# The row of maxima of an mLSTM step: read back from memory as a broadcast, in place of two small TensorE products

## The chip, the core and the metric

The kernel runs on one core of a Trainium2 chip. Its engines work at the same time and meet through semaphores: TensorE (PE, products), VectorE (DVE), ScalarE (ACT), GpSimd (POOL), and SyncE (SP), which only issues DMAs here. SBUF is the core's working memory (128 partitions), PSUM the memory that TensorE writes its products to, DRAM the chip's main memory. The metric is the device time of one execution in microseconds (us).

## The reference, cut to what matters

One inference step of a streaming encoder layer: LN0, a combined projection, two groups of heads (4 of mLSTM matrix memory, 4 of retention, each 128 wide), an output projection, and a retrieval of single-neuron experts. There are 1024 prompt tokens and 8 sample sequences of 16 tokens, together 9 blocks of 128 tokens. The change touches the mLSTM heads. For one block of L tokens, with q, k, v, the input gate `ig` and the logarithm `lf` of the forget gate:

```python
b = jnp.cumsum(lf, axis=-1)
a = ig - b
M = jnp.maximum(m[..., None], lax.cummax(a, axis=2))
dmat = jnp.exp(jnp.where(causal, a[..., None, :] - M[..., :, None], -jnp.inf))
s = jnp.einsum("bhtd,bhsd->bhts", q, k) * dmat
num = inter[..., None] * jnp.einsum("bhtd,bhde->bhte", q, C) + jnp.einsum("bhts,bhse->bhte", s, v)
h = num / jnp.maximum(jnp.abs(den), jnp.exp(-(b + M)))[..., None]
C_new = decay[..., None, None] * C + jnp.einsum("bhsd,bhse->bhde", kw, v)
```

`M` has one value per token and head. In the kernel the scores lie with the token s on partitions and the token t along the row, so `dmat` needs the row -M[t], the same on all 128 partitions, plus a causal mask, as the argument of one exponential whose per-partition bias is a[s].

## The kernel before

The program is a list of phases with a barrier of all engines between them. `modulation_phase` and `norm_gate_phase` (lines 275 to 679) make the modulation rows, the normed input h (transposed and split into a high and a low part, `hT_hi` and `hT_lo`) and all gate values, among them the tile `nM` = -M for all 9 blocks and 4 heads ([128 tokens, 9, 4]). `heads_phase` (line 682) computes the heads; later phases do the output projection and the experts, and take most of the time.

The second block of `norm_gate_phase` (lines 538 to 679) makes the gate values. At its end SP stores two small tiles (L573, L574) and waits for them, DVE splits the first head's weights (L364, 8 instructions), and PE ends with modulation products. All engines then meet at the barrier.

`heads_phase` walks 72 steps in a fixed order: 8 heads (0 to 3 mLSTM, 4 to 7 retention) by 9 blocks; step n is head n // 9, block n % 9, and block 8 is the sample block. Each engine has its own loop over the steps, written out by hand:

- PE, step n (L864 to L873): `project` makes the 24 products of step n+1 (128x512, bank `z`) in pieces (15, 3, 3 and 3), and between them stand the small products of step n: `queries` (two transposes, L821), `maxima` (L824), `scores` (L835) and, last, `results` (L839: `xo_ps`, `kv_ps`, `in_ps`). `results(n)` waits for the memory C of step n-1 (`c_ready`) and for the weighted scores `pm` of step n (`p_ready`). So PE is never more than one projection ahead of the results. PE waits in `project(n)` also until z of step n-2 was taken.
- DVE (L1007 to L1012): `middle(n)` (two weight splits in some steps, then `pm`, L967), `prepare(n+1)` (takes z into `zc`, L927, then makes `dg`, L948, and the weighted keys `kw`, L953), `close(n)` (numerator and denominator, C, L988, and the output row tile `y_r`, L1004). `y_r` has two buffers, so L1004 of step n waits for the store of step n-2.
- ACT: copies q and k (L886), makes `dm` = exp of the row plus mask (L889), the gate values, and `xo` (L903); in blocks 2 to 5 it makes the high part of the next head's weights (L358).
- SP: at the start of each head it issues the load of the next head's weights (L348, 2 MB), their bias rows (L350), the sample memories `Cs` (L754, 512 KB) and, for mLSTM heads, the normaliser column of `Cs` (L757, 1024 elements of 4 bytes); then for each step it waits for `y_r` and stores it to `y_d` (L763, 64 KB).
- POOL: stores the memories after blocks 7 and 8 of each head (L777 to L786), partly as single elements of 4 bytes (L779, 128 of them; L786, 1024).

`maxima` runs for the 36 mLSTM steps. DVE makes `dg`, the identity times -M[t] per partition; PE multiplies a tile of ones by it, which puts the row -M[t] on all partitions, and adds the mask by a second product, identity times mask, in the same bank.

Of the kernel before, what the change touches and what calls it, by code (L numbers as in the profile page):

```python
# [13 lines left out]
P = 128  # L14
# [7 lines left out]
H = 4  # L22
# [112 lines left out]
def build(nc, a, o):  # L135

    with ExitStack() as top:
# [3 lines left out]
        def dram(name, shape):  # L141
            return nc.dram_tensor(name, shape, F32).ap()
# [8 lines left out]
        gath_d = dram("gath_d", [NG * P, D])  # L151
        y_d = dram("y_d", [NTOK, 2 * H, DH])

        weight_d = dram("weight_d", [NK, NK, TD])
# [9 lines left out]
        with ExitStack() as mid:  # L164
            cst_mix.append(mid.enter_context(nc.sbuf_tensor("cst_mix", [P, NKEEP - NLATE], F32)))
            cT = mid.enter_context(nc.sbuf_tensor("cT", [P, KC, 9], F32))
            hstat = mid.enter_context(nc.sbuf_tensor("hstat", [P, NB, 2 * H, 2], F32))
            hgc = mid.enter_context(nc.sbuf_tensor("hgc", [P, KC], F32))
            W = mid.enter_context(nc.sbuf_tensor("W", [P, KC, 4 * DH], F32))
            W_parts = [mid.enter_context(nc.sbuf_tensor(name, [P, KC, 4 * DH], F32R)) for name in ("Whi0", "Wlo0")]  # L170
            with semaphores(nc) as sem:
                with ExitStack() as ctx:
                    mix = Mix(nc, ctx, sem, W, W_parts, hgc)
                    with ExitStack() as first:
                        wa = first.enter_context(nc.sbuf_tensor("wa", [P, 2, KC, WCOL], F32))
                        rows = [first.enter_context(nc.sbuf_tensor(name, [9, 2, WCOL], F32)) for name in ("b9", "mod")]
                        md = Modulation(nc, a, sem, mod_d, wa, cT, rows)
                        modulation_phase(nc, a, sem, md, cT, cst, cst_mix[0], ones)
                        norm_gate_phase(nc, a, o, sem, mod_d, ones, const, mix, md)
                    heads_phase(nc, a, o, sem, ones, const, mix, y_d, hstat)  # L180
                output_phase(nc, a, sem, mod_d, x1_d, h2_d, y_d, hstat, const, md, mix)
# [203 lines left out]

def norm_gate_phase(nc, a, o, sem, mod_d, ones, const, mix, md):
    m_p, m_s = o[4], o[8]
    ident = const("ident")
    hT_hi, hT_lo, tab, G, decS = mix.hT_hi, mix.hT_lo, mix.tab, mix.G, mix.decS
    with ExitStack() as ctx:  # L390
# [147 lines left out]
        with ExitStack() as c2:  # L538
# [29 lines left out]
            def _(sp):  # L568
# [5 lines left out]
                sp.dma_start(m_s[0], mnew[0:P:SLEN, 1, :]).then_inc(m_stored, 16)  # L574
                sp.wait_ge(m_stored, 32)

# [104 lines left out]

def heads_phase(nc, a, o, sem, ones, const, mix, y_d, hstat):
    _, _, C_p, n_p, _, S_p, C_s, n_s, _, S_s = o
# [7 lines left out]
    with ExitStack() as c2:  # L691
# [5 lines left out]
        for parts, name in ((mix.Whi, "Whi1"), (mix.Wlo, "Wlo1")):  # L697
# [7 lines left out]
        kw = sb2("kw", [P, 2, DH])  # L705
        dg = sb2("dg", [P, P])
        dm = sb2("dm", [P, P])
# [10 lines left out]
        z_done, z_taken, z_ready = sem("c_z"), sem("c_zt"), sem("c_zr")  # L718
        qk_done, qk_copied, diag_ready, mrow_done, dm_ready = (sem("c_qk"), sem("c_qkc"), sem("c_dg"), sem("c_mr"),
                                                             sem("c_dm"))  # L720
        s_done, p_ready, num_done, inter_ready, c_ready = (
# [22 lines left out]
        @block.sync  # L744
        def _(sp):
            for hd in range(2 * H):
                hh, grp, h = hd % 2, hd // H, hd % H
# [12 lines left out]
                for b in range(NB):  # L760
                    n = NB * hd + b
                    sp.wait_ge(y_ready, n + 1)
                    sp.dma_start(y_d[b * P:(b + 1) * P, hd, :], yr[:, n % 2, :]).then_inc(y_st[n % 2], 16)  # L763
# [28 lines left out]
        def _(pe):  # L792
# [30 lines left out]

            def maxima(n):  # L824
                hd, b = STEPS[n]
                sample = b == SB
                if n and STEPS[n - 1][1] == SB:
                    pe.wait_ge(c_ready, n)
                if hd // H == 0:
                    pe.wait_ge(diag_ready, n + 1)  # L830
                    pe.matmul(m_ps[:, 0, :], ones[:, :], dg[:, :], start=True, stop=False)
                    pe.matmul(m_ps[:, 0, :], ident, const("mask_st", P if sample else 0, P),
                              start=False, stop=True).then_inc(mrow_done, 1)

            def scores(n):  # L835
                pe.wait_ge(qk_copied, n + 1)
                pe.matmul(s_ps[:, 0, :], qT[:, 1, :], qT[:, 0, :], start=True, stop=True).then_inc(s_done, 1)
# [27 lines left out]
            for n in range(len(STEPS)):  # L865
                project(n + 1, 0, 5)
                queries(n)
                project(n + 1, 5, 6)
                maxima(n)
                project(n + 1, 6, 7)  # L870
                scores(n)
# [4 lines left out]
        def _(act):  # L876
            act.wait_ge(zeroed, 3)
            for n, (hd, b) in enumerate(STEPS):
# [8 lines left out]
                if not grp:  # L887
                    act.wait_ge(mrow_done, n + 1)
                    act.activation(dm[:, :], m_ps[:, 0, :], ACT.Exp, bias=G["a"][:, b, h:h + 1]).then_inc(dm_ready, 1)  # L889
                if n >= 2:  # L890
# [20 lines left out]
        def _(dve):  # L911
# [3 lines left out]
            def prepare(n):  # L915
# [30 lines left out]
                else:  # L946
                    wend = G["wend"][:, b, h:h + 1]
                    dve.tensor_scalar(dg[:, :], ident, G["nM"][:, b, h:h + 1], None, ALU.mult).then_inc(diag_ready, 1)  # L948
                if sample:
# [1086 lines left out]
```

## Time and profile before

| | |
|---|---|
| time, median of 3 runs (lowest to highest) | 3515.1 us (3512.96 to 3517.96) |
| the profiled execution: its time, its span | 3517.75 us, 3516.0 us |
| PE busy, share of the span | 3084.8 us, 88% |
| DVE / ACT / POOL busy | 84% / 30% / 53% |
| heads phase | from 196.3 to about 738 us of the span |
| mLSTM steps in it | the first 36, to 493 us |

The span runs from the first instruction to the last; the execution's own time is 1.75 us longer. The busy shares are over the whole program and say little about the heads phase, which has a different limit from the expert phase. The clock of TensorE has two levels, 2.4 and 1.2 GHz; in the profile PEclk 1.00 is the upper and 0.50 the lower. Times of rows are microseconds from the start of the span.

### The profile page before, as it was taken

What the parts mean: (1) busy time and instruction counts of PE and PEld (TensorE: products, weight loads), DVE (VectorE), ACT (ScalarE), POOL (GpSimd) and SP (SyncE); (2) the same over time, 40 slices, a digit from 0 to 9 for tenths busy, and PEclk for the clock granted to TensorE, in tenths of its full rate; (3) what the DMA queues carried; (4) which work ended last, traced back from release to release, by engine and by line L of the source; (5) the groups of instructions that cost most, each with busy time, mean ns of one, the idle gap of its engine ahead of it and who ended that gap; (6) DMA issues with size and microseconds to landing.
All of it is one profiled execution on the core that took longest, in us unless ns stands there. A gap on an engine that the chain in (4) does not pass through costs nothing. (4 is left out here: it accounts for less than half of the span.)

```text
span 3516.0 us, 48471 instructions
## 1 busy us (share of the span) xinstructions
PE 3084.8 (88%) x17621; PEld 2703.4 (77%) x17621; DVE 2945.5 (84%) x6040; ACT 1037.7 (30%) x2118; POOL 1873.9 (53%) x1657
## 2 busy tenths in 40 slices
PE   6799999979688978649999999999999999999991
PEld 2368878857688978638988888888898888898880
DVE  3545566658399999969999999999999999999986
ACT  1122222232057777722222222222222222222220
POOL 0000000000068988957777777777777777777740
PEclk7799999989898999769999999999999999999995
DMA  6413421244404442499999999999999999999964
GB/s 214 155 39 49 82 55 51 85 147 165 152 22 94 103 104 63 88 321 385 387 389 370 375 399 391 383 373 372 387 384 384 382 374 374 395 394 377 371 261 155
DMA packets 431544, 883.35 MB, mean 251 GB/s; under 512 B 196594, under 2 KB 218482, under 8 KB 429898
## 3 DMA queue, kind: packets, MB, share of 16 engines
q0 software_dynamic: 153392, 556.05, 41.3%
q1 hardware_dynamic: 277914, 324.20, 28.9%
q8 instruction: 140, 2.29, 0.3%
q14 instruction: 98, 0.80, 0.1%
HBM read 812.27 MB, written 67.87 MB: 250 GB/s over the span
## 5 line engine op out<-in xcount | busy, mean ns | idle before, releaser
L1697 POOL DMA_INDIRECT arena<-in_expert_u,experts x512 | 698.4, 1364 | 254.0 <-issue 128.0
L1697 POOL DMA_INDIRECT arena<-in_expert_v,experts x512 | 689.1, 1346 | 260.3 <-DVE arena L1826 135.4
L1826 DVE SCALAR_TENSOR_TENSOR arena<-arena,wgt 128x1024 f32<-128x1024 f32 x508 | 650.7, 1281 | 27.5 <-DMA arena<-in_expert_v,experts 4.0
L1817 DVE CUSTOM_DVE_ANT_1 arena<-arena,h2T 128x1024 f32<-128x1024 f32 x512 | 608.6, 1216 | 19.9 <-DMA arena<-in_expert_u,experts 18.9
L1456 POOL TENSOR_SCALAR hotJ<-cst,pickT 128x128 f32<-128x128 f32 x560 | 446.7, 815 | 142.6 <-ACT pickT L1429 97.7
L1713 PE MATMUL a<-h2T_hi,uhi 128*128 128x320 f32 x2048 | 345.5, 311 | 53.3 <-DVE ulo L1832 53.3
L1735 PE MATMUL v<-vhi,whi 128*128 128x512 f32 x768 | 306.3, 399 | 77.4 <-DVE vlo L1840 68.3
L1713 PEld LDWEIGHTS a<-h2T_hi,uhi 128*128 128x128 f32 x2048 | 315.6, 189 | 59.8 <-DVE ulo L1832 54.9
L1713 PE MATMUL a<-h2T_lo,uhi 128*128 128x320 f32 x2048 | 344.4, 311 | 0.0
L1713 PE MATMUL a<-h2T_hi,ulo 128*128 128x320 f32 x2048 | 342.5, 309 | 0.0
L1713 PEld LDWEIGHTS a<-h2T_lo,uhi 128*128 128x128 f32 x2048 | 313.6, 189 | 0.0
L1713 PEld LDWEIGHTS a<-h2T_hi,ulo 128*128 128x128 f32 x2048 | 311.5, 188 | 0.0
L1735 PE MATMUL v<-vlo,whi 128*128 128x512 f32 x768 | 301.9, 393 | 0.0
L1735 PE MATMUL v<-vhi,wlo 128*128 128x512 f32 x768 | 301.3, 392 | 0.0
L1788 ACT ACTIVATE whi<-w 128x640 fp32r<-128x640 f32 x128 | 94.8, 740 | 676.3 <-DVE w L1847 621.1
L1347 PE MATMUL q<-h2T,wq 128*128 128x128 f32 x2304 | 288.0, 281 | 6.7 <-DMA wq<-in_w_pq 4.3
L1347 PEld LDWEIGHTS q<-h2T,wq 128*128 128x128 f32 x2304 | 277.8, 198 | 7.5 <-issue 4.7
L1783 ACT ACTIVATE w<-a 128x320 f32<-128x320 f32 x256 | 110.1, 432 | 568.8 <-PE a L1713 567.8
L1387 PE MATMUL w<-hotI,hotJ 128*128 128x128 f32 x1280 | 190.3, 298 | 85.0 <-ACT hotI L1419 66.5
L807 PE MATMUL z<-Whi,hT_hi 128*128 128x512 f32 x576 | 250.0, 434 | 6.8 <-POOL zc L772 6.8
L777 POOL DMA_DIRECT2D out<-C x8 | 4.5, 565 | 460.1 <-DVE C L988 460.1
L1387 PEld LDWEIGHTS w<-hotI,hotJ 128*128 128x128 f32 x1280 | 173.9, 211 | 90.3 <-issue 58.7
(312 smaller groups left out, 5967.6 us busy)
## 6 DMA issues: line engine op xcount, KB each, us to landing
ub<-in_expert_uT SPq DMA_DIRECT2D x128, 512.0 KB, 7.0
arena<-in_expert_v SPq DMA_DIRECT2D x128, 512.0 KB, 8.2
weight_d<-arena SPq DMA_DIRECT2D x10, 4096.0 KB, 21.1
arena<-weight_d SPq DMA_DIRECT2D x128, 320.0 KB, 6.4
wa<-in_w_ada SPq DMA_DIRECT2D x10, 2048.0 KB
W<-in_w_heads SPq DMA_DIRECT2D x8, 2048.0 KB, 15.4
wq<-in_w_pq SPq DMA_DIRECT2D x4, 2048.0 KB, 17.2
arena<-in_expert_u,experts POOLq DMA_INDIRECT x512, 8.0
```

The costliest lines, as they stand in the source:

```text
L777: pool.dma_start((S_p if grp else C_p)[0, 0, h, :, :], C[:, hh, 0:DH]).then_inc(stored[hh], 16)
L807: mm = pe.matmul(flat(zps[n % 2]), x[:, k, cols], w[hd % 2][:, k, :], start=(k == 0 and i == 0), stop=(k == KC - 1 and i == 2))
L1347: mm = pe.matmul(qps[hc // 4 % 2][:, hc % 4, :], wq[:, k, hc * P:(hc + 1) * P], h2T[:, k, slot * P:(slot + 1) * P], start=(k == 0), stop=( ...
L1387: mm = pe.matmul(wps[n % 2][:, t, :], hotJ[:, n % NH, t, :], hotI[:, n % NH, t, :], start=True, stop=True)
L1456: ins = pool.tensor_scalar(hotJ[:, n % NH, t, :], iota, pickT[:, n // QUADS % NPT, 1, at + t:at + t + 1], None, ALU.is_equal)
L1697: pool.indirect_dma_start(ring[:, r, :], None, table, bass.IndirectOffsetOnAxis(experts[:, gb, k % SLOTS:k % SLOTS + 1], 0)).then_inc(land ...
L1713: mm = pe.matmul(aps[c][:, :], u[:, n % 2, k, :], h[:, k, cols], start=(i == 0 and k == 0), stop=(i == 2 and k == KC - 1))
L1735: mm = pe.matmul(out, x[:, w_slot(n), t * P:(t + 1) * P], v[:, q, h * 512:(h + 1) * 512], start=(first and q == 0 and i == 0), stop=(q == ...
L1783: act.activation(w[:, n % 2, c * HT:(c + 1) * HT], aps[c][:, :], ACT.Gelu).then_inc(gelu_done, 1)
L1788: act.activation(whi[:, w_slot(n), :], w[:, n % 2, :], ACT.Copy).then_inc(w_hi, 1)
L1817: dve.tensor_tensor_reduce(u, u, h2, 1.0, 0.0, ALU.mult, ALU.add, dots[:, k:k + 1]).then_inc(used, 1)
L1826: dve.scalar_tensor_tensor(dst, src, wk, dst, ALU.mult, ALU.add).then_inc(used, 1)
```

## The change

Four DMAs at the end of `norm_gate_phase` write `nM` to a new tensor `nm_d` in DRAM, [4 heads, 9 blocks, 128 tokens]: one DMA for a head, with 128 x 9 single elements of 4 bytes. SP waits for them before the barrier. In `heads_phase` SP loads, for each mLSTM step, the 128 values of `nm_d[hd, b]` into one of three buffers `mr`, each partition the same 512 bytes. The loads of steps 0 and 1 stand at the head of SP's queue, that of step n+2 ahead of the wait for `y_r` of step n. DVE waits for the row and adds the mask (`mk`), in place of making `dg`. ACT's exponential reads `mk` from SBUF, in place of `m_ps` from PSUM. `maxima` and its two products are gone; its wait for C after a sample block now stands at `scores`.

```diff
+                for h in range(H):
+                    sp.dma_start(nm_d[h].rearrange("b t -> t b"), G["nM"][:, :, h], allow_slow_non_contiguous=True
+                                 ).then_inc(m_stored, 16)
+                sp.wait_ge(m_stored, 16 * (2 + H))
...
+            def load_row(n):
+                if n < H * NB:
+                    hd, b = STEPS[n]
+                    sp.dma_start(mr[:, n % NM, :], nm_d[hd, b].partition_broadcast(P)).then_inc(mr_in[n % NM], 16)
+
+            load_row(0)
+            load_row(1)
             for hd in range(2 * H):
...
                 for b in range(NB):
                     n = NB * hd + b
+                    load_row(n + 2)
                     sp.wait_ge(y_ready, n + 1)
...
-            def maxima(n):
-                hd, b = STEPS[n]
-                sample = b == SB
+            def scores(n):
                 if n and STEPS[n - 1][1] == SB:
                     pe.wait_ge(c_ready, n)
-                if hd // H == 0:
-                    pe.wait_ge(diag_ready, n + 1)
-                    pe.matmul(m_ps[:, 0, :], ones[:, :], dg[:, :], start=True, stop=False)
-                    pe.matmul(m_ps[:, 0, :], ident, const("mask_st", P if sample else 0, P),
-                              start=False, stop=True).then_inc(mrow_done, 1)
...
-                    act.wait_ge(mrow_done, n + 1)
-                    act.activation(dm[:, :], m_ps[:, 0, :], ACT.Exp, bias=G["a"][:, b, h:h + 1]).then_inc(dm_ready, 1)
+                    act.wait_ge(mask_ready, n + 1)
+                    act.activation(dm[:, :], mk[:, :], ACT.Exp, bias=G["a"][:, b, h:h + 1]).then_inc(dm_ready, 1)
...
-                    dve.tensor_scalar(dg[:, :], ident, G["nM"][:, b, h:h + 1], None, ALU.mult).then_inc(diag_ready, 1)
+                    dve.wait_ge(mr_in[n % NM], 16 * (n // NM + 1))
+                    dve.tensor_tensor(mk[:, :], mr[:, n % NM, :], const("mask_st", P * sample, P), ALU.add
+                                      ).then_inc(mask_ready, 1)
```

The order on SP at the start of head 1, before (`y_d` is the store of a step's output row tile, and x9 stands for the nine steps of the head):

```order
54 L749 DMA hgc<-in_hg_cols 128x8
55 L348 DMA W<-in_w_heads 128x4096 [waits c_wlo]
56 L350 DMA bh<-in_b_heads 128x512
57 L754 DMA Cs<-in_state_mlstm_C 128x8x128
58 L757 DMA Cs<-in_state_mlstm_n 128x8x1
59 L763 DMA y_d<-y_r 128x128 [waits c_yr] x9
```

And SP there in the changed kernel (`mr` is the broadcast row):

```order
73 L762 DMA hgc<-in_hg_cols 128x8
74 L349 DMA W<-in_w_heads 128x4096 [waits c_wlo]
75 L351 DMA bh<-in_b_heads 128x512
76 L767 DMA Cs<-in_state_mlstm_C 128x8x128
77 L770 DMA Cs<-in_state_mlstm_n 128x8x1
78 L755 DMA mr<-nm_d 128x128
79 L777 DMA y_d<-y_r 128x128 [waits c_yr]
80 L755 DMA mr<-nm_d 128x128
81 L777 DMA y_d<-y_r 128x128 [waits c_yr]
```

The row in line 78 is that of step 11 (the head's third), the store in line 79 that of step 9 (its first). A row load stands ahead of every store.

DVE in the changed kernel, from `pm` of step 10 (line 306) through `prepare(11)` (307 to 309) into `close(10)`:

```order
306 L972 SCALAR_TENSOR_TENSOR pm<-s_ps,dm 128x128 [waits c_dm,c_s]
307 L930 TENSOR_TENSOR zc<-z,bh 128x512 [waits c_z]
308 L952 TENSOR_TENSOR mk<-mr,cst_mix 128x128 [waits c_mr2,c_zt]
309 L958 TENSOR_SCALAR kw<-zc,g_wend 128x128
310 L985 TENSOR_TENSOR nm<-in_ps,xo 128x129 [waits c_int]
311 L986 SCALAR_TENSOR_TENSOR rd<-nm 128x1 [waits order_0]
```

Where line 308 stands now, `dg<-cst,g_nM` stood before, with no wait for a DMA. The rest of the order is as before.

PE in a step of head 0, before, from `queries` to `scores`:

```order
120 L821 MATMUL qk_ps<-cst,zc 128x128 [waits c_zt]
121 L821 MATMUL qk_ps<-cst,zc 128x128
122 L807 MATMUL z<-Whi,hT_hi 128x512
123 L807 MATMUL z<-Wlo,hT_hi 128x512
124 L807 MATMUL z<-Whi,hT_lo 128x512
125 L831 MATMUL m_ps<-dg,ones 128x128 [waits c_dg]
126 L832 MATMUL m_ps<-cst_mix,cst 128x128
127 L807 MATMUL z<-Whi,hT_hi 128x512
128 L807 MATMUL z<-Wlo,hT_hi 128x512
129 L807 MATMUL z<-Whi,hT_lo 128x512
130 L837 MATMUL s_ps<-qT 128x128 [waits c_qkc]
```

The same piece in the changed kernel:

```order
120 L835 MATMUL qk_ps<-cst,zc 128x128 [waits c_zt]
121 L835 MATMUL qk_ps<-cst,zc 128x128
122 L821 MATMUL z<-Whi,hT_hi 128x512
123 L821 MATMUL z<-Wlo,hT_hi 128x512
124 L821 MATMUL z<-Whi,hT_lo 128x512
125 L821 MATMUL z<-Whi,hT_hi 128x512
126 L821 MATMUL z<-Wlo,hT_hi 128x512
127 L821 MATMUL z<-Whi,hT_lo 128x512
128 L842 MATMUL s_ps<-qT 128x128 [waits c_qkc]
```

Two products went; six products of the projection now stand between the transposes and the scores.

## Rows read from the trace of the kernel before

**Rows 1.** Busy time by stretch: us, then each engine's busy time (instructions), PEclk, DMA share, GB/s.
```profile
340.00:410.00 70.00, 67.48 (x361) 56.70 (x361) 40.08 (x136) 19.35 (x62) 3.00 (x5) 1.00 0.33 59
410.00:482.00 72.00, 69.04 (x362) 58.02 (x361) 40.01 (x135) 19.49 (x63) 2.88 (x5) 0.98 0.31 57
```
**Rows 2.** Timeline of PE, step 20: start, duration, engine, line, operation.
```profile
371.47 0.40 PE L807 MATMUL z<-Wlo,hT_hi 128*128 128x512 f32 x1
371.70 0.40 PE L807 MATMUL z<-Whi,hT_lo 128*128 128x512 f32 x1
371.94 0.38 PE L831 MATMUL m_ps<-dg,ones 128*128 128x128 f32 x2
...
372.61 0.39 PE L807 MATMUL z<-Wlo,hT_hi 128*128 128x512 f32 x1
```
**Rows 3.** One line of the kernel (L948): duration ns min/median/max.
```profile
L948 DVE TENSOR_SCALAR dg<-cst,g_nM x36: 285/287/290, 206.5 to 478.3; 128x128 f32<-128x128 f32 x36
```
**Rows 4.** Timeline of DVE in a retention step.
```profile
485.66 0.28 DVE L938 TENSOR_TENSOR rt<-zc,tab 128x128 f32<-128x128 f32 x1
```
**Rows 5.** Timeline of SP, head 1: the store of its first step.
```profile
298.66 3.17 SPq L763 DMA_DIRECT2D y_d<-y_r  x1
```
**Rows 6.** Timeline of SP, start of head 2.
```profile
351.57 0.43 SPq L348 DMA_DIRECT2D W<-in_w_heads  x1
...
359.59 13.56 SPq L763 DMA_DIRECT2D y_d<-y_r  x1
```
**Rows 7.** DMA issues at 298.5 to 299.2: KB each, median us to landing.
```profile
y_d<-y_r SPq DMA_DIRECT2D x1, 64.0 KB, 5.5
```
**Rows 8.** DMA issues at 359 to 360.
```profile
y_d<-y_r SPq DMA_DIRECT2D x1, 64.0 KB, 15.9
```
**Rows 9.** DMA issues from 195 to 740.
```profile
y_d<-y_r SPq DMA_DIRECT2D x71, 64.0 KB, 1.6
...
out<-C POOLq DMA_DIRECT2D x4, 0.5 KB, 7.3
out<-Cs POOLq DMA_DIRECT2D x4, 4.0 KB, 18.7
```
**Rows 10.** Waits from 197 to 490: us in total, times, longest.
```profile
DVE y_r L1004 <- DMA y_d<-y_r: 17.3, 3, 6.5
```
**Rows 11.** Timeline of DVE, steps 19 to 21 of head 2; idle before in brackets.
```profile
360.76 0.29 DVE L948 TENSOR_SCALAR dg<-cst,g_nM 128x128 f32<-128x128 f32 x1
...
363.24 0.35 DVE L1004 SCALAR_TENSOR_TENSOR y_r<-hs,hstat,gt 128x128 f32<-128x128 f32 x1
...
367.84 0.29 DVE L948 TENSOR_SCALAR dg<-cst,g_nM 128x128 f32<-128x128 f32 x1
...
375.58 0.35 DVE L1004 SCALAR_TENSOR_TENSOR y_r<-hs,hstat,gt 128x128 f32<-128x128 f32 x1 [5.29 <-DMA y_d<-y_r]
```
**Rows 12.** Timeline of PE, head 2: results of step 20, projection after results of 21.
```profile
366.91 0.38 PE L848 MATMUL xo_ps<-C,qT 128*128 128x129 f32 x2
...
377.64 0.48 PE L807 MATMUL z<-Whi,hT_hi 128*128 128x512 f32 x1
```
**Rows 13.** Timeline of PE, head 1, as the clock is low; idle before in brackets.
```profile
302.81 0.79 PE L837 MATMUL s_ps<-qT 128*128 128x128 f32 x2 [3.42 <-ACT qT L886]
...
307.57 0.63 PE L807 MATMUL z<-Whi,hT_lo 128*128 128x512 f32 x1
308.00 0.63 PE L807 MATMUL z<-Whi,hT_hi 128*128 128x512 f32 x1
```
**Rows 14.** Busy time by stretch, as in rows 1, in head 1.
```profile
308.00:310.00 2.00, 2.00 (x9) 1.63 (x8) 1.82 (x8) 0.36 (x1) 0.00 (x0) 0.82 0.00 0
```
**Rows 15.** Timeline of SP, end of the gate phase and start of the heads.
```profile
179.11 0.72 SPq L574 DMA_DIRECT2D out<-mnew  x1
196.27 0.33 SPq L348 DMA_DIRECT2D W<-in_w_heads  x1
...
197.93 3.13 SPq L757 DMA_DIRECT2D Cs<-in_state_mlstm_n  x1
```

More of the change, by code:

```diff
@@ L152, in build @@
         y_d = dram("y_d", [NTOK, 2 * H, DH])
+        nm_d = dram("nm_d", [H, NB, P])
         weight_d = dram("weight_d", [NK, NK, TD])
@@ L178, in build @@
                         modulation_phase(nc, a, sem, md, cT, cst, cst_mix[0], ones)
-                        norm_gate_phase(nc, a, o, sem, mod_d, ones, const, mix, md)
-                    heads_phase(nc, a, o, sem, ones, const, mix, y_d, hstat)
+                        norm_gate_phase(nc, a, o, sem, mod_d, ones, const, mix, md, nm_d)
+                    heads_phase(nc, a, o, sem, const, mix, y_d, hstat, nm_d)
                 output_phase(nc, a, sem, mod_d, x1_d, h2_d, y_d, hstat, const, md, mix)
@@ L383, in mixer_banks, with norm_gate_phase @@
     return zps, qk_ps, m_ps, s_ps, in_ps, xo_ps, kv_ps
-def norm_gate_phase(nc, a, o, sem, mod_d, ones, const, mix, md):
+def norm_gate_phase(nc, a, o, sem, mod_d, ones, const, mix, md, nm_d):
     m_p, m_s = o[4], o[8]
@@ L574, in _ @@
                 sp.dma_start(m_s[0], mnew[0:P:SLEN, 1, :]).then_inc(m_stored, 16)
-                sp.wait_ge(m_stored, 32)
+                for h in range(H):
+                    sp.dma_start(nm_d[h].rearrange("b t -> t b"), G["nM"][:, :, h], allow_slow_non_contiguous=True
+                                 ).then_inc(m_stored, 16)
+                sp.wait_ge(m_stored, 16 * (2 + H))
             @block.tensor
@@ L679, in _, with heads_phase @@
                     mix.split_lo(dve, 0, k)
-def heads_phase(nc, a, o, sem, ones, const, mix, y_d, hstat):
+def heads_phase(nc, a, o, sem, const, mix, y_d, hstat, nm_d):
     _, _, C_p, n_p, _, S_p, C_s, n_s, _, S_s = o
@@ L705, in heads_phase @@
         kw = sb2("kw", [P, 2, DH])
-        dg = sb2("dg", [P, P])
+        NM = 3
+        mr_in = [sem(f"c_mr{i}") for i in range(NM)]
+        mr, mk = sb2("mr", [P, NM, P]), sb2("mk", [P, P])
         dm = sb2("dm", [P, P])
@@ L718, in heads_phase @@
         z_done, z_taken, z_ready = sem("c_z"), sem("c_zt"), sem("c_zr")
-        qk_done, qk_copied, diag_ready, mrow_done, dm_ready = (sem("c_qk"), sem("c_qkc"), sem("c_dg"), sem("c_mr"),
-                                                             sem("c_dm"))
+        qk_done, qk_copied, mask_ready, dm_ready = (sem("c_qk"), sem("c_qkc"), sem("c_mk"),
+                                                   sem("c_dm"))
         s_done, p_ready, num_done, inter_ready, c_ready = (
@@ L822, in queries @@
                 mm.then_inc(qk_done, 1)
-            def maxima(n):
-                hd, b = STEPS[n]
-                sample = b == SB
+            def scores(n):
                 if n and STEPS[n - 1][1] == SB:
                     pe.wait_ge(c_ready, n)
-                if hd // H == 0:
-                    pe.wait_ge(diag_ready, n + 1)
-                    pe.matmul(m_ps[:, 0, :], ones[:, :], dg[:, :], start=True, stop=False)
-                    pe.matmul(m_ps[:, 0, :], ident, const("mask_st", P if sample else 0, P),
-                              start=False, stop=True).then_inc(mrow_done, 1)
-            def scores(n):
                 pe.wait_ge(qk_copied, n + 1)
@@ L867, in _ @@
                 queries(n)
-                project(n + 1, 5, 6)
-                maxima(n)
-                project(n + 1, 6, 7)
+                project(n + 1, 5, 7)
                 scores(n)
```

## The prediction, made before the changed kernel was run

> **What bounds the kernel now.** I read the busy time by stretch first. In the mLSTM stretch of heads 2 and 3 PE is busy 67.5 of 70 us and DVE 40 [rows 1]: PE sets the pace there. The reader is to see both that and the missing 2.5 us. The step length comes from DVE's timeline: `dg` of one step at 360.76, of the next at 367.84, so 7.08 us a step [rows 11]. Then the waits: in this stretch DVE waits three times, 17.3 us together, for a store of `y_r` before it may write that buffer again [rows 10]. SP's and DVE's timelines show where: at the start of a head. For head 2 the weights' load is issued at 351.57, the store of the head's first output tile at 359.59, and that store lands 15.9 us later, at 375.5 [rows 6, 8], though a store of 64 KB lands in 1.6 us as a median [rows 9]. It is queued behind 2.8 MB of weights and memories. DVE gets on at 375.58 [rows 11] and PE can start its next projection at 377.64 [rows 12]. In head 1 the store leaves SP only at 298.66, since SP sits on the issues ahead of it, and lands 5.5 us later, at 304.2 [rows 5, 7]. So at each head start something small waits in a long queue, and the change puts a new small thing, which is needed sooner, into that same queue.
>
> **The change part by part.**
>
> *The two products go.* From the last projection product before them (371.70) to the second one behind them (372.61) are 0.91 us [rows 2]. Two projection products alone would take two slots of 0.23 us (371.47 to 371.70, rows 2). The pair therefore costs 0.45 us of PE a step. Where PE sets the pace a step shrinks from 7.08 to 6.63 us, and 36 steps would give 16.2 us, if nothing else waited. No other engine bounds the step: DVE needs 40 of 72 us.
>
> *DVE's instruction is exchanged.* `dg` takes 287 ns [rows 3]; a sum of two 128x128 tiles in SBUF has a near row in the rotary products, 0.28 us [rows 4]. Nothing changes, and DVE has slack. ACT's exponential reads SBUF instead of PSUM; ACT is busy 19 of 70 us [rows 1]. Both count as 0. The wait for C after a sample block moves behind three more projection products; it can only be covered better.
>
> *Head 0.* Its rows 0 and 1 are ahead of the weights in the queue, and row 2 has two steps to arrive while no stores of an earlier head fill the queues (no `y_r` wait occurs there: all three are in heads 1 to 3). 9 steps x 0.45 = -4.05 us.
>
> *Heads 1 to 3: the row of the third step is late.* SP's order shows the load of the third step's row right behind the weights, the bias, `Cs` and its column, and right ahead of the store of the first step. So it is issued when that store was (298.66 and 359.59) and, in the same queue, should land when that store did: about 304.2 and 375.5 [rows 5 to 8]. Of head 2: DVE wants it where `dg` of step 20 stood, at 360.76 [rows 11], 14.7 us too early. Behind the waiting instruction on DVE stand `kw`, `close(19)`, which makes C and the output, and `pm` of step 20; PE's `results(20)`, which it reached at 366.91 [rows 12], needs C and `pm`. Before, DVE waited only in `close(20)`, a step further on. When the row lands, DVE needs from `mk` to the end of `y_r` the 2.83 us from 360.76 to 363.24 plus 0.35 [rows 11], then 0.3 for `pm`; PE then does `in_ps` (some 0.4 at the low clock) and starts the next projection. That is 375.58 + 2.83 + 0.3 + 0.5 = 379.2, where before it was 377.64: 1.5 us later, and with one whole step more still to do (the projection then started is that of step 22; before it was that of step 23). The old wait for the store is gone, since the store has landed too. Six mLSTM steps of the head follow, each 0.45 shorter; what the first three gained is lost in the wait. Per head: 7.08 + 1.5 - 6 x 0.45 = +5.9 us, and for three heads +17.7 us. I take heads 1 and 3 as head 2. The lower end, no late row, is -2.25 a head (five steps' gain behind the old wait).
>
> A page of the Trainium skill speaks against this. "DMA: Bandwidth & Descriptors", section "Anatomy of one DMA, SWDGE (gpsimd) path", fits a DMA as about 2.0 us plus its bytes over 436 GB/s (for GpSimd's path; here it is SP's), an estimate of 2.15 us for a row of 64 KB. By that rule the row of head 2 would be there at 361.8 and cost PE nothing. The trace agrees with it for a store into an empty queue and not at a head's start.
>
> *The clock.* PE will stand still from about 366 to 378, in each of the three heads. In head 1 it stood 3.4 us, came back at 302.81, and projection products then came every 0.43 us [rows 13] until the clock rose inside 308 to 310 (mean 0.82, so at 308.7) [rows 14]: 5.9 us at the lower level, 1.2 GHz. In that time it does 0.23/0.43 of the work: 2.7 us lost. Head 2 has none of this now (1.00, rows 1): +2.7. Head 1 pays 1.0 of it already (the 2.1 us from its projection's restart at 306.6, half lost): +1.7. Head 3 has 0.98 over 72 us [rows 1], so 2.9 us at the lower level, 1.3 lost: +1.4. Together +5.8 us; from 0 (the clock doesn't fall further) to 9.
>
> *The four stores of nM.* SP is free at 179.83 [rows 15]. The nearest issue is the load of 1024 elements of 4 bytes into an empty queue, 3.13 us [rows 15]; 1152 elements are 3.5 us, and four of them end at 193.9. If the last lands as a 64 KB store does (1.6, rows 9), that is 195.5, before the heads phase's first issue at 196.27: cost 0, hidden by PE's modulation products and DVE's weight splits. But single elements land slowly: 128 of them take 7.3 us [rows 9], 5.7 more than 64 KB in pieces of 512 bytes. Four such, one behind the other: 179.8 + 1.6 + 4 x 5.7 = 204.2, which is 8 us past the end of the block. The other end is the store of 1024 elements, 18.7 us [rows 9], though that one goes behind 512 KB: four are 74.8, to 254.6, +58. I take +8, since the time grows far less than the number of elements (8 times as many, 18.7 for 7.3, with another store ahead). All engines wait for it at the barrier.
>
> *Sum.* -4.05 + 17.7 + 5.8 + 8 = +27.4 us. Against the profiled execution, 3517.75 us, that is 3545.2; its span plus 1.75. The profiled execution is 2.65 us above the median of the runs, so the forecast for the median is 3515.1 + 27.4 = 3542.5 us, slower by 0.8%.
>
> **The rivals.**
>
> *A: only head 1 is late.* A row needs about 2.15 us from its issue, whatever is ahead. Head 2's is then in time (361.8; PE needs it by about 363.8, since `results(20)` wants `pm` at about 367), and so is head 3's; head 1's is issued at 298.66, so it lands at 300.8, 3.4 us earlier than I take it: +5.9 - 3.4 + 1.7 = +4.2. Heads 2 and 3 keep the old wait: -4.5. With head 0 and the stores of nM: -4.05 + 4.2 - 4.5 + 8 = +3.7, 3518.8 us. For it: a row is a read from DRAM and not a store. Against it: the queue is the same, and the store right behind took 15.9 us. Chance 0.06.
>
> *B: no row is late, faster.* The place is the third step of heads 1 to 3; it decides at 4.2 us from issue to landing (359.6 to 363.8), and in head 1 also needs SP not to sit on the issues until 298.66. Then -4.05 - 3 x 2.25 = -10.8: 3504.3 us if the stores of nM are hidden, 3512.3 if they cost 8. For it: 24 of 36 steps are bound by PE beyond doubt. Against it: rows 5 to 8, both times. Chance 0.06 for the first, 0.03 for the second.
>
> *C: the element stores are far slower*, each as the 18.7 us row: +58 in place of +8, 3592 us. For it: 4608 single elements, more than any store here. Against: most of those 18.7 us is the traffic ahead. Chance 0.06.
>
> **How the numbers follow.** The forecast has 0.79. Its own ends: 3528.8 with neither the clock nor the nM stores costing anything, 3556 with 14 us for those stores and 2.5 us more for each head. I put the range at 3525 to 3556; A, B and C lie outside, 0.21. 0.2% is 7 us, about what a measurement of this kernel can tell from no change, so within 0.2% is 3508 to 3522. Slower: forecast and C, 0.85. Same: A and the second half of B, 0.09. Faster: 0.06.
>
> **What would show it.** In the profile after: projection products back to back where `m_ps` stood, and steps of 6.6 us; three waits of DVE at `mk` for the DMA of `mr`, of about 12 to 17 us, one at the third step of each of heads 1 to 3, and no waits of `y_r` there; PE idle some 12 us and PEclk 0.50 for about 6 us behind each; the first weight issue of the heads phase at about 204 in place of 196.27. The prediction is wrong if the rows of the third steps land within 4 us of their issue, if DVE's wait is there but PE restarts with no step more to do, or if the heads phase starts at 196 or past 215.

## The result, and the profile after

| | before | after |
|---|---|---|
| time, median of 5 runs on one chip | 3517.96 us (3512.96 to 3527.17) | 3543.28 us (3538.14 to 3552.28) |
| ratio | | 1.0074, 95% interval 1.0055 to 1.0093 |
| span of the profiled execution | 3516.0 us | 3541.5 us |

The changed kernel is slower by 0.7%. Cut at the issues of the weights' loads on SP, the two spans differ as follows. "Gate phase" is from the last small state store to the first projection product.

| stretch | before | after | difference | predicted |
|---|---|---|---|---|
| gate phase, end | 18.2 | 29.9 | +11.7 | +8 |
| first product to head 1's weights | 80.7 | 76.0 | -4.7 | -4.05 |
| head 1 | 73.5 | 80.7 | +7.2 | +7.6 (5.9 + 1.7) |
| head 2 | 70.0 | 78.2 | +8.3 | +8.6 (5.9 + 2.7) |
| head 3 | 71.9 | 75.6 | +3.7 | +7.3 (5.9 + 1.4) |
| all the rest | | | -0.6 | 0 |

The rest is not as steady as this pair makes it look: in a second pair of profiles (e8 and e9 below) it differs by -5.0 us.

The waits from 190 to 530 us of after, all engines (engine, line waited for: us in total, times, longest):

```profile
DVE mk L952 <- DMA mr<-nm_d: 50.2, 3, 19.5
PEld xo_ps L853 <- DVE C L993: 40.0, 3, 16.0
ACT dm L892 <- DVE mk L952: 39.0, 3, 15.7
PE xo_ps L853 <- DVE C L993: 38.7, 3, 15.6
```

Three waits, one in each of heads 1 to 3; the wait for `y_r` of [rows 10] is gone from these heads. DVE's timeline shows the three, and the output row behind the second one:

```profile
311.29 0.29 DVE L952 TENSOR_TENSOR mk<-mr,cst_mix 128x128 f32<-128x128 f32 x1 [19.49 <-DMA mr<-nm_d]
...
389.48 0.29 DVE L952 TENSOR_TENSOR mk<-mr,cst_mix 128x128 f32<-128x128 f32 x1 [16.59 <-DMA mr<-nm_d]
...
391.97 0.35 DVE L1009 SCALAR_TENSOR_TENSOR y_r<-hs,hstat,gt 128x128 f32<-128x128 f32 x1
...
465.35 0.29 DVE L952 TENSOR_TENSOR mk<-mr,cst_mix 128x128 f32<-128x128 f32 x1 [14.15 <-DMA mr<-nm_d]
```

PE in head 2, which answers to [rows 12]; it does its one projection ahead, stands still, and restarts at the lower clock:

```profile
378.41 0.40 PE L821 MATMUL z<-Whi,hT_lo 128*128 128x512 f32 x1
391.57 0.80 PE L853 MATMUL xo_ps<-C,qT 128*128 128x129 f32 x2 [12.77 <-DVE C L993]
...
393.02 0.78 PE L821 MATMUL z<-Whi,hT_hi 128*128 128x512 f32 x1
...
395.73 0.63 PE L821 MATMUL z<-Whi,hT_hi 128*128 128x512 f32 x1
396.16 0.43 PE L821 MATMUL z<-Wlo,hT_hi 128*128 128x512 f32 x1
```

SP in head 2, against [rows 6], and the landing of the row issued at 373.50, against [rows 8]. The issue of the 4-byte column (L770) and of the row hold SP for 19 us together, and the row lands 15.9 us after its issue:

```profile
364.63 0.43 SPq L349 DMA_DIRECT2D W<-in_w_heads  x1
...
367.50 5.96 SPq L770 DMA_DIRECT2D Cs<-in_state_mlstm_n  x1
373.50 12.97 SPq L755 DMA_DIRECT2D mr<-nm_d  x1
386.52 0.43 SPq L777 DMA_DIRECT2D y_d<-y_r  x1
```
```profile
mr<-nm_d SPq DMA_DIRECT2D x1, 64.0 KB, 15.9
```

The clock falls to the lower level behind each stop. Stretches of head 2 (columns as in [rows 1]):

```profile
380.00:384.00 4.00, 0.00 (x0) 0.00 (x0) 0.00 (x0) 0.00 (x0) 0.00 (x0) 0.82 0.53 54
384.00:396.00 12.00, 4.43 (x13) 3.80 (x14) 5.82 (x24) 2.31 (x6) 0.00 (x0) 0.50 0.28 65
396.00:400.00 4.00, 4.00 (x20) 3.25 (x20) 1.47 (x3) 1.18 (x4) 0.00 (x0) 0.97 0.12 33
```

It is back 4.7 us after PE's restart at 391.57 (4.4 us in head 1, 3.9 in head 3). In head 0 the projection products run straight on where `m_ps` stood. From the first line below to the last are 0.47 us, where [rows 2] have 0.91 from 371.70 to 372.61:

```profile
232.71 0.40 PE L821 MATMUL z<-Whi,hT_lo 128*128 128x512 f32 x1
232.94 0.40 PE L821 MATMUL z<-Whi,hT_hi 128*128 128x512 f32 x1
233.18 0.39 PE L821 MATMUL z<-Wlo,hT_hi 128*128 128x512 f32 x1
```

In the gate phase the four stores of `nM` are issued in 3.23 us, and SP then waits 23.7 us for them:

```profile
178.78 3.23 SPq L577 DMA_DIRECT2D nm_d<-g_nM  x4
206.84 0.82 SPq L755 DMA_DIRECT2D mr<-nm_d  x2
```
```profile
SPq L539 <- DMA nm_d<-g_nM: 23.7, 1, 23.7
```

DMA queues and issues from 176 to 196 us: 4639 packets with 0.02 MB in them fill the 16 engines (the share is the sum of the packets' times, so it can pass 100%), and POOL's 18 KB stores, on their own queue, land after 19.4 us:

```profile
q1 hardware_dynamic: 4639, 0.02, 104.5%
...
mod_d<-mod POOLq DMA_DIRECT2D x2, 18.0 KB, 19.4
```

The next table shows where each kernel spends its steps. "Head 2" is the time from the issue of its weights' load to that of head 3; "its steps" are the distances from one `zc` of DVE to the next in it, all in us. The large number (bold) holds the wait; the steps ahead of it are free of waits.

| kernel | head 2 | its steps |
|---|---|---|
| before | 70.0 | 7.08 7.08 **10.14** 7.11 7.08 7.08 7.08 7.19 |
| before again (e8) | 68.3 | 7.07 7.08 **8.53** 7.11 7.07 7.08 7.08 7.19 |
| after | 78.2 | 6.63 **20.25** 8.34 6.65 6.63 6.66 6.63 6.76 |
| products left out (e1) | 68.7 | 6.63 6.65 **10.91** 8.11 6.63 6.65 6.64 6.75 |
| rows four steps ahead (e4) | 68.1 | 6.63 6.65 **11.88** 6.63 6.63 6.65 6.63 6.76 |
| rows five steps ahead, one transposed store, three `y_r` buffers (e10) | 62.9 | 6.64 6.64 6.64 6.66 6.63 6.65 6.63 6.76 |

### The profile page after: what moved, and what is told of

Its sections match the earlier page's. It is cut to its first block and busy times, and to the rows that moved or that the text cites. A ratio compares the mean times of both kernels' runs of the same rounds, so it can differ in the third digit from the quotient of the medians.

```text
span 3541.5 us, 48263 instructions
## 1 busy us (share of the span) xinstructions
PE 3069.1 (87%) x17477; PEld 2687.8 (76%) x17477; DVE 2946.4 (83%) x6040; ACT 1034.8 (29%) x2118; POOL 1860.1 (53%) x1657
## 5 line engine op out<-in xcount | busy, mean ns | idle before, releaser
L1702 POOL DMA_INDIRECT arena<-in_expert_u,experts x512 | 689.4, 1347 | 259.8 <-issue 127.1
L1822 DVE CUSTOM_DVE_ANT_1 arena<-arena,h2T 128x1024 f32<-128x1024 f32 x512 | 608.9, 1217 | 20.1 <-DMA arena<-in_expert_u,experts 19.5
L1740 PEld LDWEIGHTS v<-vhi,whi 128*128 128x128 f32 x768 | 144.8, 189 | 125.3 <-issue 83.4
```

Source lines behind the costliest of these rows:

```text
L1702: pool.indirect_dma_start(ring[:, r, :], None, table, bass.IndirectOffsetOnAxis(experts[:, gb, k % SLOTS:k % SLOTS + 1], 0)).then_inc(land ...
L1740: mm = pe.matmul(out, x[:, w_slot(n), t * P:(t + 1) * P], v[:, q, h * 512:(h + 1) * 512], start=(first and q == 0 and i == 0), stop=(q == ...
L1822: dve.tensor_tensor_reduce(u, u, h2, 1.0, 0.0, ALU.mult, ALU.add, dots[:, k:k + 1]).then_inc(used, 1)
```

## The experiments

"Heads 1 to 3" is the sum of their three periods, each from one weights' issue to the next. It is 215.4 us in the first profile of before and 234.6 us in that of after. Ratios are against the kernel before, with their 95% intervals.

**e1: the products alone are removed**, from the kernel before.

```diff
-                    pe.matmul(m_ps[:, 0, :], ones[:, :], dg[:, :], start=True, stop=False)
-                    pe.matmul(m_ps[:, 0, :], ident, const("mask_st", P if sample else 0, P),
-                              start=False, stop=True).then_inc(mrow_done, 1)
...
-                    act.activation(dm[:, :], m_ps[:, 0, :], ACT.Exp,
+                    act.activation(dm[:, :], dg[:, :], ACT.Exp,
```

> This is the kernel before without the two TensorE products of a step: ScalarE's exponential reads the tile dg instead, so the broadcast row and the causal mask are left out; no store of nM, no row loads. It prices the gain alone. My theory (0.45 us a step where TensorE sets the pace, lost in the steps ahead of the old wait for the output store at the start of heads 1 to 3): head 0 4 to 5 us shorter, heads 1 to 3 2 to 2.5 us shorter each, together -11.4 us, 3506 us against 3517.5, ratio 0.9967. Rival P1, TensorE bound in all 36 steps: -16.2 us, 4.05 in each head. Rival P2, the gain is hidden elsewhere: no change, heads as long as before.

Measured: 3509.16 us, ratio 0.9984 (0.9967 to 1.0001). Head 0 to head 1's weights: 76.8 us, -3.9. Heads 1 to 3: 208.2 us, -7.3 against the first profile of before and only -1.0 against the second (e8). So the gain of 0.45 us a step is real (6.63 against 7.08), and head 0 keeps it. At the other heads' starts DVE only comes sooner to the same landing of the `y_r` store (longest wait 8.3 us, 6.5 before), PE stands still longer (in head 2 2.5 us for `pm`, 2.0 before), and the step behind runs at the lower clock: 8.11 us in place of 7.11. A second stop of PE lies ahead of that one, for `qT` (1.2 us in head 2 and 4.3 in head 1; 0.5 and 3.4 before). It is a wait for the weights and not for `y_r`; e10 shows its chain.

**e2: the four stores alone**, in the kernel before.

```diff
-                sp.wait_ge(m_stored, 32)
+                for h in range(H):
+                    sp.dma_start(nm_d[h].rearrange("b t -> t b"), G["nM"][:, :, h], allow_slow_non_contiguous=True
+                                 ).then_inc(m_stored, 16)
+                sp.wait_ge(m_stored, 16 * (2 + H))
```

> The kernel before plus the four stores of nM with their wait, and nothing else of the change (nobody reads them). My theory: the stores hold the barrier by themselves, so the heads phase starts 28.8 us after the start of the last small state store (before 17.2, in the changed kernel 28.8), +11.7 us; the heads are as long as before; 3529 us, ratio 1.0033. Rival S1, the later start in the changed kernel comes from something else (the late landing of GpSimd's modulation store by chance): 0, start at 17.2. Rival S2, the stores also disturb head 0's loads: more than +11.7, head 0 longer than 81.8 us.

Measured: 3521.0 us, ratio 1.0009 (0.9996 to 1.0023). The gate phase's end grew by 9.4 us, not 11.7, so rival S1 falls; head 0 took 80.6 us between the weights' issues, so S2 does too. The whole ratio gives 3.2 us (-1.4 to 8.1), and the 1.0033 that was expected lies outside: the time of the whole shows less than the phase does. The heads, whose code is that of before, took 206.4 us in this profile where before had 215.4. That was the first sign that one execution's heads differ from the next by several us, and it is what e8 and e9 look at. PE of this kernel, first product of the heads phase:

```profile
206.76 0.79 PE L811 MATMUL z<-Whi,hT_hi 128*128 128x512 f32 x1 [16.19 <-POOL zc L776]
```

**e3 and e4: the row loads three, and four, steps ahead** in the changed kernel, in place of two (four and five buffers). The edit of e4; e3 has 4, 3 and 3 in the places of 5, 4 and 4.

```diff
-        NM = 3
+        NM = 5
...
-            load_row(0)
-            load_row(1)
+            for n in range(4):
+                load_row(n)
...
-                    load_row(n + 2)
+                    load_row(n + 4)
```

> The changed kernel with four row buffers and each row loaded three steps ahead in place of two. The row of a head's third step is then issued ahead of the head's weights, that of the fourth step behind them. My theory (what counts is the place behind the weights in the queue, and when it is wanted): the long wait at the third step is gone; the fourth step's row lands at the same time as before but is wanted one step later, so the wait is 7 us shorter and TensorE has one projection less left to do. Heads 1 to 3 together 2 to 9 us longer than in the kernel before (19.1 longer in the changed kernel), total 3517.5 + 11.7 - 4.7 + 5 = 3529.5 us. Rival Q1, the row loads as such (36 x 64 KB in pieces of 512 bytes) slow the transfers of the head start: heads as long as in the changed kernel, 3543 us.

> The changed kernel with five row buffers and each row loaded four steps ahead. My theory: no wait for a row anywhere; the old wait for the output store comes back at the third step of heads 1 to 3, as in the kernel before; heads 1 to 3 are then 2.25 us shorter each than before, head 0 4.7 us shorter, the four stores of nM still cost 11.7: 3517.5 + 11.7 - 4.7 - 6.8 = 3517.7 us, no change against before. Rival Q1, the row loads as such slow the head starts: 3543 us. A third possibility: 36 more transfers in the queue delay the output stores; then the old waits are longer than 6.5 us.

Measured: e3 3531.91 us, 1.0050 (1.0032 to 1.0068); e4 3516.13 us, 1.0003 (0.9989 to 1.0016). The waits from 190 to 530 us, first of e3, then of e4:

```profile
DVE mk L952 <- DMA mr<-nm_d: 29.7, 3, 11.5
...
PE xo_ps L853 <- DVE C L993: 8.7, 3, 3.3
```
```profile
DVE y_r L1009 <- DMA y_d<-y_r: 24.7, 4, 8.8
```

With three steps ahead the fourth step's row is the late one, and PE waits about 3 us a head for the C behind it (heads 1 to 3: 220.3 us, 4.9 above the first profile of before); with four the wait for `mr` is gone and the old one for `y_r` is back (209.1 us). Rival Q1 falls with both. The waits for `y_r` are longer than before's 6.5 us (8.8 and 7.0 in heads 1 and 2), which the third possibility forecast, but e1 has 8.3 with no row load at all, so more transfers are not needed to explain them. Against after, 0.71% of the time went with the late row alone, some 25 us, and nothing else of the change was touched. That is the step of the prediction that carried the sign.

**e5: one transposed store of nM** in place of the four. PE transposes `nM` ([128, 36]) between two modulation products, ACT copies it, SP stores 36 rows of 512 bytes.

```diff
-                for h in range(H):
-                    sp.dma_start(nm_d[h].rearrange("b t -> t b"), G["nM"][:, :, h], allow_slow_non_contiguous=True
-                                 ).then_inc(m_stored, 16)
+                sp.wait_ge(nmT_copied, 1)
+                sp.dma_start(nm_d.rearrange("b h t -> (b h) t"), nmT[:, :]).then_inc(m_stored, 16)
```

> The changed kernel with the stores of nM made differently: TensorE transposes the tile (one product), ScalarE copies the 36 rows, and one store of 36 pieces of 512 bytes takes the place of 4608 elements of 4 bytes. Rows still two steps ahead. My theory: the cost of the stores is that of their single elements, so the barrier falls back to 17 to 18 us after the last small state store, 11 us less; heads 1 to 3 keep their long waits for the row. 3543 - 11 = 3532 us. Rival T1, the cost is that SP waits for any store there (a wait and a landing of a few us): only 4 to 6 us less.

Measured: 3537.15 us, 1.0049 (1.0031 to 1.0068). The end of the gate phase is 18.4 us, that of before, though this store is issued 4.7 us behind the last small state store (179.21) and the first of the four 0.8 us behind it:

```profile
183.91 0.33 SPq L579 DMA_DIRECT2D nm_d<-nmT  x1
196.58 1.09 SPq L761 DMA_DIRECT2D mr<-nm_d  x2
```

POOL's `mod_d` stores land after 1.8 us again. So rival T1 falls, and the cost in this phase is that of single elements. In ratio the gain on after is 0.25%, some 9 us, where 11 was forecast; the late rows are all still there, as expected (`mk` waits 48.2 us).

**e6: the row loads on ACT's queue**, in the changed kernel, two steps ahead as there.

```diff
-                    load_row(n + 2)
...
+            def load_row(n):
+                if n < H * NB:
+                    hd, b = STEPS[n]
+                    act.dma_start(mr[:, n % NM, :], nm_d[hd, b].partition_broadcast(P)).then_inc(mr_in[n % NM], 16)
```

> The changed kernel with the row loads issued from ScalarE's queue in place of SP's, at the head of ScalarE's step n for step n+2; all else the same. My theory: the row is late since it stands in SP's queue behind the weights and behind SP's own long issue. From another queue it is issued in time, and shares the DMA engines with the weights instead of waiting for them: landing in 3 to 8 us, wanted 13 us after its issue, so no wait for a row, and 3543 - 26 = 3517 us less what ScalarE's 36 issues cost (0.4 us each, beside TensorE's work). Rival U1, the DMA engines themselves are the queue (a small transfer waits for all that was issued before it on any queue): landing still 15 to 20 us, waits of 7 us or more, 3535 us or above.

Measured: 3514.46 us, 0.9997 (0.9984 to 1.0011). The time is what was expected and the reason is not. DMA issues at 283.8, 1.1 us behind the weights' issue on SP, and at 290.5:

```profile
mr<-nm_d ACTq DMA_DIRECT2D x1, 64.0 KB, 21.0
```
```profile
mr<-nm_d ACTq DMA_DIRECT2D x1, 64.0 KB, 15.3
```

Another engine's queue doesn't pass the weights: I had allowed 3 to 8 us. The Trainium skill ("DMA: Bandwidth & Descriptors", section "Issuing engines are not separate DMA queues") says that DMAs started by ScalarE, SyncE or GpSimd run on the same 16 engines and interleave. These 21.0 us agree that ACT's queue has no engines of its own; that interleaving would bring the row in early they do not show, since it landed with the weights (22.0 us after their issue). What helped is that ACT reaches its loop's head earlier than SP comes out of its issues, so that the third step's row was issued ahead of the weights and only the fourth's was late (DVE waits 7.7, 6.6 and 4.7 us). PE stands still 4.6, 3.4 and 2.6 us at these starts and 5.3, 3.4 and 3.6 in e4, so this late row costs no more than the store of `y_r` does there; 3.9 of the 4.6 us are the wait for `qT` behind the weights.

**e7: four steps ahead, with the transposed store** (e4's and e5's edits together).

> Four steps of lead and the transposed store together. My theory: both costs are gone and the gain is left: 3517.5 - 11.5 + 1 = 3507 us, ratio 0.997. If the gains don't add, because the earlier start of the heads only moves the same waits, it stays at 3512 or above.

Measured: 3511.86 us, 0.9980 (0.9967 to 0.9993). The two repairs add up: 1.0003 less the 0.25% that e5 gained on after is 0.9978. The 0.997 that was expected lies within the interval. What is left is head 0's 4 us and some 3 us more. DVE's wait for `y_r` is now the longest seen, 9.2 us.

**e8 and e9: the kernels before and after, profiled again.**

> The kernel before, unchanged, profiled a second time, to see how far the waits at the heads' starts differ from one execution to the next. The stores kernel runs the same code in the heads as before, yet its three heads 1 to 3 took 206.4 us together, where the profile of before had 215.4. Theory V (the landing behind the weights differs by execution): heads 1 to 3 take 205 to 215 us here, and the longest wait for the y_r store differs by over 0.5 us from 6.5 in at least two heads. Rival V2 (the code or addresses of the stores kernel make its heads faster, and before repeats itself): 215 us within 1, waits 6.5, 5.3, 5.5 within 0.3.

> The changed kernel, profiled a second time. Its heads 1 to 3 took 234.6 us together, with waits for the row of 19.5, 16.6 and 14.2 us. Theory V: the waits move by 1 to 3 us in at least one head, the sum stays at 230 to 238 us, so that against either profile of before the heads cost 15 to 30 us more. In every case the row of the third step lands over 12 us after its issue in heads 2 and 3. Rival (the waits shown were an outlier and the typical one is 5 us or more shorter): a sum under 225 us.

Measured, waits from 190 to 530 us, first of before, then of after:

```profile
DVE y_r L1004 <- DMA y_d<-y_r: 20.0, 4, 6.7
```
```profile
DVE mk L952 <- DMA mr<-nm_d: 46.1, 3, 17.3
```

Heads 1 to 3 took 209.2 us (71.7, 68.3, 69.2) and 230.6 us (79.2, 76.3, 75.0). Two of before's three waits moved by more than 0.5 us (5.3 to 3.7 and 5.5 to 4.3), so theory V holds. After less before is +7.6, +8.0 and +5.8 in this pair, +21.4 together; +19.1 in the first pair. The gate phase's end was 18.2 and 27.7: +9.5.

**e10: e7 with rows five steps ahead and three `y_r` buffers.** Mask and exponential are written in place into `mr`, to make room.

```diff
-        NM = 5
+        NM = 6
...
-        yr, gt, hs, st = sb2("y_r", [P, 2, DH]),
+        NY = 3
+        yr, gt, hs, st = sb2("y_r", [P, NY, DH]),
...
-                    dve.wait_ge(y_st[pb], 16 * (n // 2))
+                    dve.wait_ge(y_st[n % NY], 16 * (n // NY))
```

> The kernel with the transposed store and rows loaded further ahead, now with both small transfers of a head's start taken out of the way: rows five steps ahead (six buffers; mask and exponential are written in place, to make room), and three buffers for y_r in place of two. What is left in the kernel with four steps ahead: PE stands still 5.3, 5.6, 3.5 and 2.4 us at the starts of heads 1 to 4 behind DVE's wait for the y_r store, 16.8 us, and comes back at the lower clock. With three buffers the store of the head's first step is wanted at the fourth step, about 23.7 us after the weights' issue, where it landed at 24.7, 26.6 and 23.3 us. Theory S (the small transfers behind the weights are all that the heads' starts lose): the waits of DVE shrink to 0 to 3 us, PE's idle to under 1.5 us a head, the periods of heads 1 to 3 from 70.1, 72.3, 68.7 to 64 to 67 us each; the time is 3494 us (3488 to 3500), ratio 0.9935. Rival T (the transfers only come later when DVE no longer holds the stores back, or weights and memories themselves are late): PE's idle keeps its 14 us, 3510 us, with waits on W or on Cs in place of y_r. Rival R (the row of the sixth step is now late): a wait for mr of 2 us or more near the sixth step.

It changes three things against e7 at once. Measured: 3500.72 us, 0.9958 (0.9940 to 0.9976), the fastest here; the nine times go from 3489.3 to 3503.1. No wait of DVE for a DMA is left in the stretch. Heads 2 and 3 take 62.9 and 63.2 us, below the 64 to 67 expected, with every step at 6.6 us and the clock at 1.00:

```profile
337.65:400.57 62.92, 62.92 (x327) 52.59 (x325) 40.41 (x134) 18.75 (x61) 2.88 (x5) 1.00 0.38 75
```

Head 1 keeps 70.5 us. There the large transfer itself is late: its weights land 22.7 us after their issue, ACT's split waits for them, `qT` stands behind that split on ACT, and PE waits for `qT`:

```profile
289.97 1.15 ACT L359 ACTIVATE Whi<-W 128x512 fp32r<-128x512 f32 x2 [7.92 <-DMA W<-in_w_heads]
...
291.44 0.80 PE L848 MATMUL s_ps<-qT 128*128 128x128 f32 x2 [4.70 <-ACT qT L895]
```

Theory S is right in heads 2 and 3, rival T in head 1, and R did not occur. The expectation had put all of PE's stops in the kernel with four steps of lead to the `y_r` store. That was a misreading: in head 2 of e7, 4.6 of the 5.6 us are this same wait for `qT` behind the weights, and the weights landed after 23.0 us there. In head 2 of e10 they landed after 17.5. So the free head 2 comes from two things, the third buffer and the earlier weights, and this run does not part them. The median is 7 us above the 3494 forecast and the ratio of 0.9935 lies outside the interval; the profiled execution itself, with head 1's 70.5 us in it, took 3492.8 us, so head 1 does not explain that.

Nor is all of the 0.4% the products': a third `y_r` buffer could serve the kernel before too, and no run has it there. An estimate from the steps: of the 5.4 to 7.1 us by which head 2 is shorter than in the two profiles of before, 9 x 0.45 = 4.05 us are the products, the rest the waits.

## Why the prediction was right, step by step

- *The sum.* It came closer than its terms: +27.4 forecast and +25.5 between the profiled spans, since the gate phase cost 3.7 us more and heads 1 to 3 cost 4.4 us less. That they offset is luck; in the second pair the spans differ by 20.7 us.
- *The products, -0.45 us a step.* Right: 6.63 to 6.76 us a step in head 0 and in every free step after it, 7.07 to 7.19 before. Head 0 gave -4.7 and -5.2 us in the two pairs, -3.9 in e1, for a forecast of -4.05. What goes beyond 4 us lies ahead of the first `zc`: after has 9 products of the first projection 0.4 us or more apart, before 12, so the clock rose sooner there. That is no gain of the products.
- *The row of the third step is late, in each of heads 1 to 3.* Right in place and in mechanism: e4 takes away the lateness and nothing else, and some 25 us go. The mechanism held, its size was somewhat too large: the prediction's own price for the same difference is 30.3 us (17.7 + 5.8, against -6.75 with no row late). The three DVE waits were forecast at 12 to 17 us and were 19.5, 16.6 and 14.2 (17.3, 15.3 and 13.6 in e9). PE's idle was forecast at about 12 us and was 15.6, 12.8 and 10.3.
- *Landing as the store of before did.* Right: head 1's row landed after 6.8 us and head 2's after 15.9, beside 5.5 and 15.9 [rows 7, 8]; in e9 they took 5.8 and 12.9. Rival A falls with that. A row into an empty queue takes 3.2 us, where A had estimated 2.15.
- *The restart.* 379.2 in head 2 is 27.6 us behind the weights' issue at 351.57; it came 28.4 us behind it (393.02 less 364.63).
- *The three heads and the clock together*, forecast +23.5: +19.1 and +21.4 measured. The clock stayed low for 4.4, 4.7 and 3.9 us after the restart, where 5.9 was assumed (6.0, 3.6 and 4.0 in e9). And head 3 was taken as head 2, but its row landed after 14.7 us and cost 3.7 and 5.8 in place of 7.3.
- *The stores of nM.* The term of +8 was mis-sized: +11.7 in the profile after, +9.4 and +9.5 in e2 and e9. Its parts were further off than the sum. The issue was taken as 14 us and took 3.23; the landing was taken as 4 x 5.7 + 1.6 = 24.4 us from 179.8, and the barrier opened 28 us after the issue. And these stores also delay POOL's `mod_d` stores behind which the barrier waits too, which the prediction did not see. They land at 205.9 and 206.1 us, SP is released at 205.7; which of the two holds the barrier is not shown.
- *Rival B*, faster with no row late: its conditions hold in e4 and e7. Its prices were 3512.3 (with the stores) and 3504.3 us (without) where before has 3515.1, that is 0.9992 and 0.9969; measured 1.0003 and 0.9980. It was too hopeful by 0.1%, about 4 us, and a part of this is shown: it counted five steps' gain a head in full, while the longer stop ahead of them brings a step at the lower clock (8.11 us in head 2 of e1).

What stays open: why the same heads 1 to 3 take 206 to 215 us in different executions (before, e8, and e2 with the same code there), and what makes the transfers of a head's start so late. The prediction laid it to the 2.8 MB ahead. But at the start of the program's head 0 the same weights land after 8.2 us, and the kernel before has this at the starts of heads 4 and 5, both retention heads with the same loads:

```profile
W<-in_w_heads SPq DMA_DIRECT2D x1, 2048.0 KB, 18.5
...
out<-Cs POOLq DMA_DIRECT2D x1, 4.0 KB, 17.7
```
```profile
W<-in_w_heads SPq DMA_DIRECT2D x1, 2048.0 KB, 10.4
```

At head 4, as at heads 1 to 3, POOL stores the 1024 single elements of the mLSTM head just ended (L786) at the moment of the weights' issue; at head 5 there is no such store, and no wait for `y_r` behind the weights either. All twelve traces have it so: 16.6 to 23.4 us at heads 1 to 4, 8.0 to 10.6 at heads 0, 5 and 6, for the same 2 MB. SP's own column of 1024 elements is loaded at head 0 too and does not slow it. So the long queue goes with POOL's element store and not with the 2.8 MB alone. No run takes that store away, so this is not shown as the cause; it is the first thing to try here.

Nor is it shown what passes between about 200 us, when the `nM` packets have ended, and 205.7, when SP is released.

## What to carry to other kernels

A small load that is cheap alone costs what is under way when it is issued: look for the large loads ahead of it and for single-element stores on other queues beside it. Place it by where it will be issued in the worst head, count its lead in steps against that landing, and only then decide whether it may replace work on an engine. Store a tile as rows and not as single elements, since a transpose and a copy cost less than the elements. When a wait at the start of a stage is repaired, look for the next transfer that was hidden behind it; here, with the element stores, the late row and the store of `y_r` all out of the way, the kernel is 0.4% faster than before, and part of that is the third buffer and not the change.

## What the runs showed of the hardware

- 4608 single elements of 4 bytes (18 KB) hold the DMA engines for some 15 us, and their issuer waits 23.7 us (21.7 in e2 and e9), though the issue takes 3.23 us; the same bytes in 36 rows of 512 bytes cost nothing that can be seen.
- They also delay a transfer of another engine's queue: POOL's 18 KB from 1.8 to 19.4 us.
- A 64 KB load issued within 11 us behind a head's weights (2.8 MB with what follows) lands after 13 to 16 us from SP's queue and 15 to 21 from ACT's; into an empty queue it takes 3.2.
- The weights' 2 MB land after 17 to 23 us at the heads where POOL stores 1024 single elements at the same time (1 to 4), and after 8 to 11 us at those where it does not (0, 5 and 6), in all twelve traces.
- A short stop of PE can cost more than itself: behind one of 1.76 us (e8, head 3) the next step took 7.15 us, behind one of 2.96 us (before, head 3) 8.67 us, behind one of 3.6 us (e4, head 3) 8.25 in place of 6.7.
- The same kernel's heads 1 to 3 differ by 4 to 6 us between two profiles (215.4 and 209.2 before, 234.6 and 230.6 after).
